# Query projections of a hybrid decoder layer made token-major and turned on TensorE, in place of feature-major by pair of heads

### What is the reference?

```python
D_MODEL, SEQ, HEAD_DIM = 1024, 1024, 64        # 4 heads = 2 pairs in each of 3 kinds of attention
def hybrid_mixer(x, w_in, f_bias, conv_w, w_out, rel_bias):
    proj = x @ w_in
    (sb_q, sb_k, sb_v, dl_q, dl_k, dl_v, fx_q, fx_k, fx_v,
     cv_b, cv_c, cv_h, fx_f) = jnp.split(proj, points, axis=-1)      # 256 columns each, fx_f 4
    out_a = stick_breaking_attention(sb_q, sb_k, sb_v)
    out_b = dilated_window_attention(dl_q, dl_k, dl_v, rel_bias)
    out_c = forgetting_attention(fx_q, fx_k, fx_v, log_f)
    out_d = cv_b * conv3(cv_c * cv_h)
    return concatenate([out_a, out_b, out_c, out_d]) @ w_out
x = layer_norm(ALPHA * x + hybrid_mixer(x))
x = layer_norm(ALPHA * x + (silu(x @ w_gate) * (x @ w_up)) @ w_down)
```

### What does the change do?

The two query steps of a kind become one step, `("q", kind)`: x of the own tokens stands in TensorE, the weights of both pairs move, 256 columns wide, three matmuls for each of 8 chunks. A new step `qrow` copies the result, scaled, to SBUF on ScalarE. A new step `qturn` transposes it in two TensorE operations into the other half of the same bank. From there ScalarE writes the high part and VectorE the low part, for both pairs at once. The query weights are loaded in two halves of four chunks each; the number of loads and their size stay. In kind 0 the turn comes behind the first value tile; in kinds 1 and 2 it takes the place in the list that the second query step had.

```diff
-    shorts = {0: [], 1: [("q", 2), ("q", 3), ("c", 0), ("h", 0), ("b", 0)],
-              2: [("q", 4), ("q", 5), ("c", 1), ("h", 1), ("b", 1)]}
+    shorts = {0: [], 1: [("q", 1), ("qturn", 1), ("c", 0), ("h", 0), ("b", 0)],
+              2: [("q", 2), ("qturn", 2), ("c", 1), ("h", 1), ("b", 1)]}
...
-            s += [("evac", "k", 0, 0), ("evac", "k", 0, 1), ("q", 0), ("evac", "q", 0), ("q", 1)]
+            s += [("evac", "k", 0, 0), ("evac", "k", 0, 1), ("q", 0), ("qrow", 0)]
...
             s.append(("v", kind, t))
+            if kind == 0 and t == 0:
+                s += [("qturn", 0), ("evac", "q", 0)]
...
-                s += [[("evac", "q", 1)], [("evac", "k", 1, 1)], [], []][hd] + [("scan", hd)] * (hd < 3)
+                s += [[], [("evac", "k", 1, 1)], [], []][hd] + [("scan", hd)] * (hd < 3)
...
-        units += [("wk", 2 * kind), ("wq", 2 * kind), ("wq", 2 * kind + 1), ("wk", 2 * kind + 1),
+        units += [("wk", 2 * kind), ("wq", kind, 0), ("wq", kind, 1), ("wk", 2 * kind + 1),
...
# ScalarE
-                        act.wait_ge(q_summed, pr + 1)
+                        act.wait_ge(q_turned, kind + 1)
                         for h in range(2):
                             for rows in (own_rows(h), own_rows(1 - h)):
-                                op = act.activation(q_hi[rows, pr % 2, h, :], bank[own_rows(h), 0:P], ACT.Copy,
-                                                    scale=-SCALE)
+                                op = act.activation(q_hi[rows, :, h, :], by_pairs(bank)[own_rows(h), :, :], ACT.Copy)
...
+                elif what == "qrow":
+                    kind = a[0]
+                    act.wait_ge(done, DONE["q", kind])
+                    if kind:
+
+                        act.wait_ge(q_turned, kind)
+                    act.activation(q_row[:, :], ps[:, BANK["q", kind], 0:2 * P], ACT.Copy, scale=-SCALE)\
+                       .then_inc(q_rowed, 1)
...
# VectorE
-                        chain(dve.tensor_copy(q_part[:, :], bank[:, P:2 * P]))
-                        dve.tensor_tensor(bank[:, 0:P], bank[:, 0:P], q_part[:, :], ALU.add).then_inc(q_summed, 1)
...
-                            op = dve.scalar_tensor_tensor(
-                                out=q_lo[rows, pr % 2, h, :], in0=bank[rows, 0:P], scalar=-SCALE,
-                                in1=q_hi[rows, pr % 2, h, :].bitcast(F32), op0=ALU.mult, op1=ALU.subtract)
+                            op = dve.tensor_tensor(q_lo[rows, :, h, :], by_pairs(bank)[rows, :, :],
+                                                   q_hi[rows, :, h, :].bitcast(F32), ALU.subtract)
...
# TensorE
+                elif what == "q":
+
+                    kind = a[0]
+                    bank_free(st)
+                    for k in range(KC):
+                        if k % 4 == 0:
+                            split_ready(INDEX["wq", kind, k // 4])
+                        op = product(ps[:, BANK[st], 0:2 * P], x_cols(k, slice(OWN, S)),
+                                     chunk(weight("wq", kind, k // 4), k % 4, 2 * P), k == 0, k == KC - 1)
+                    op.then_inc(done, 1)
+
+                elif what == "qturn":
+                    kind = a[0]
+                    pe.wait_ge(q_rowed, kind + 1)
+                    if kind == 0:
+                        pe.wait_ge(consts_ready, 2)
+                    for pair in range(2):
+                        op = pe.transpose(by_pairs(ps[:, BANK["q", kind], :])[:, pair, :],
+                                          q_row[:, pair * P:(pair + 1) * P], ident[:, :])
+                    op.then_inc(q_turned, 1)
```

More of the change, by code:

```diff
@@ L102, in steps_in_order @@
                     short = shorts[kind][after_sub[sub]]
-                    s += [short, ("evac",) + short]
-                    if short == ("q", 2):
+                    s.append(short)
+                    if short[0] == "q":
+                        s.append(("qrow", kind))
+                    else:
+                        s.append(("evac", "q", kind) if short[0] == "qturn" else ("evac",) + short)
+                    if short == ("q", 1):
                         s.append(("scan", 3))
@@ L198, in plan @@
         units += [("ks", k // 2)] * (k % 2 == 0) + x_parts(k)
-    units += [("wq", 0), ("wq", 1), ("wv", 0, 0), ("wv", 0, 1)]
+    units += [("wq", 0, 0), ("wq", 0, 1), ("wv", 0, 0), ("wv", 0, 1)]
     for kind in (1, 2):
         ch = kind - 1
-        units += [("wk", 2 * kind), ("wq", 2 * kind), ("wq", 2 * kind + 1), ("wk", 2 * kind + 1),
+        units += [("wk", 2 * kind), ("wq", kind, 0), ("wq", kind, 1), ("wk", 2 * kind + 1),
                   ("wc", ch), ("wh", ch), ("wb", ch), ("wv", kind, 0), ("wv", kind, 1)]
@@ L218, in plan @@
             used = [("wk", st[1])]
-        elif what in ("q", "c", "h", "b"):
+        elif what in ("c", "h", "b"):
             used = [("w" + what, st[1])]
-        elif what == "v":
-            used = [("wv", st[1], 0), ("wv", st[1], 1)]
+        elif what in ("q", "v"):
+            used = [("w" + what, st[1], 0), ("w" + what, st[1], 1)]
         elif what == "o":
@@ L268, in plan @@
         if at >= 0 and u[:2] != ("wv", 0):
-            while steps[min(at + 1, len(steps) - 1)][0] in ("evac", "silu", "mix", "mixsplit", "scan", "convsplit", "cum", "norm"):
+            while steps[min(at + 1, len(steps) - 1)][0] in ("evac", "qrow", "silu", "mix", "mixsplit", "scan", "convsplit", "cum", "norm"):
                 at += 1
@@ L347 @@
 WITH_HI = [t for t in TASKS if t[0] in "kv"]
-BANK = {("k", 0, 0): 3, ("k", 0, 1): 4, ("q", 0): 0, ("q", 1): 6, ("k", 1, 0): 7, ("k", 1, 1): 5}
+BANK = {("k", 0, 0): 3, ("k", 0, 1): 4, ("q", 0): 0, ("k", 1, 0): 7, ("k", 1, 1): 5}
 BANK.update({("k", 3, 0): 4, ("k", 5, 0): 4})
@@ L364, in task_done, with layer @@
     return DONE[("k",) + t[1:] + (1,) if t[0] == "k" else t]
-def layer(nc, w_start, w_feat, w_v0, w_v, w_out, w_gu, w_down, xt, x_own, seen, blank, f_bias, conv_w, rel_bias,
+def layer(nc, w_start, w_feat, w_q, w_v0, w_v, w_out, w_gu, w_down, xt, x_own, seen, blank, f_bias, conv_w, rel_bias,
           ln1_g, ln1_b, ln2_g, ln2_b, out):
@@ L418, in layer @@
         rel_t = sb(early, "rel_t", [4, BUCKETS])
-        q_part = sb(early, "q_part", [P, P])
+        q_row = sb(early, "q_row", [P, 2 * P])
         conv_wt = sb(early, "conv_wt", [P, 3, 2])
@@ L478, in layer @@
         bias_ready = sem("bias_ready")
-        q_summed, q_hi_done = sem("q_summed"), sem("q_hi_done")
+        q_rowed, q_turned, q_hi_done = sem("q_rowed"), sem("q_turned"), sem("q_hi_done")
         conv_ready, conv_hi, conv_lo = sem("conv_ready"), sem("conv_hi"), sem("conv_lo")
@@ L550, in by_heads, with by_pairs @@
             return values.rearrange("p (a h n) -> p a h n", a=2, h=2)
+        def by_pairs(bank):
+            return bank[:, 2 * P:4 * P].rearrange("p (a n) -> p a n", n=P)
         def by_queries(bank):
@@ L583, in source @@
                     return xt[a[0], :, a[1] * HALF:(a[1] + 1) * HALF] if a[1:] else xt[a[0]]
-                if what in ("wk", "wq"):
-                    return w_feat[6 * (what == "wq") + a[0]]
+                if what == "wk":
+                    return w_feat[a[0]]
+                if what == "wq":
+                    return w_q[a[0], a[1]]
                 if what in ("wb", "wc", "wh"):
-                    return w_feat[12 + 2 * ("wb", "wc", "wh").index(what) + a[0]]
+                    return w_feat[6 + 2 * ("wb", "wc", "wh").index(what) + a[0]]
                 if what == "wv":
@@ L622, in _ @@
                         sp.dma_start(rel_t[:, :], rel_bias).then_inc(rel_loaded, 16)
-                    if UNITS[n] == ("wq", 1):
+                    if UNITS[n] == ("wq", 0, 1):
                         small_loads()
@@ L785, in _ @@
                     elif a[0] == "q":
-                        pr = a[1]
-                        if pr >= 2:
-                            act.wait_ge(z_ready, 4 * (pr // 2))
+                        kind = a[1]
+                        if kind:
+                            act.wait_ge(z_ready, 4 * kind)
                         else:
                             act.wait_ge(consts_ready, 5)
-                        act.wait_ge(q_summed, pr + 1)
+                        act.wait_ge(q_turned, kind + 1)
                         for h in range(2):
                             for rows in (own_rows(h), own_rows(1 - h)):
-                                op = act.activation(q_hi[rows, pr % 2, h, :], bank[own_rows(h), 0:P], ACT.Copy,
-                                                    scale=-SCALE)
+                                op = act.activation(q_hi[rows, :, h, :], by_pairs(bank)[own_rows(h), :, :], ACT.Copy)
                         op.then_inc(q_hi_done, 1)
@@ L969, in _ @@
                     elif a[0] == "q":
-                        pr = a[1]
-                        chain(dve.tensor_copy(q_part[:, :], bank[:, P:2 * P]))
```

(24 more changed lines are left out.)

### What does the profiler show before the change?

One profiled execution on the slowest core, in us unless ns is written; L12 is line 12 of the kernel. 1 busy time (PEld: TensorE's weight loads), 2 busy tenths in 40 slices (PEclk: granted clock), 3 DMA queues, 4 the chain that ended last, 5 costly groups with the idle time before them and its releaser, 6 DMA issues.

```text
span 322.0 us, 5222 instructions; the slowest of 8 cores (318.8 to 322.0 us)
## 1 busy us (share of the span) xinstructions
PE 309.1 (96%) x1904; PEld 270.4 (84%) x1904; DVE 196.2 (61%) x313; ACT 190.0 (59%) x291; POOL 130.0 (40%) x88
## 2 busy tenths in 40 slices
PE   5999999999999999999999998999999999999991
PEld 4788999988989999889889997888888888888880
DVE  1680539436554553245556324567999888888936
ACT  3661695555635842546545636745977778777730
POOL 4885352553867687535513994950000000000000
PEclk9799999999999999999999999999999999999998
DMA  6998451040672521924324587795799999999901
GB/s 156 333 308 290 120 198 42 0 130 2 174 220 76 185 67 56 277 64 133 130 80 178 151 311 221 241 301 218 224 301 321 352 343 338 317 312 347 323 25 65
DMA packets 18770, 63.85 MB, mean 198 GB/s; under 512 B 2480, under 2 KB 2480, under 8 KB 18744
## 3 DMA queue, kind: packets, MB, share of 16 engines
q1 hardware_dynamic: 18744, 63.51, 61.6%
HBM read 62.94 MB, written 0.56 MB: 197 GB/s over the span
## 4 chain that ended last, share of the span: by engine, by line
PE 94%; DVE 3%; DMA 2%; ACT 1%; issue 0%; SPq 0%; DVEq 0%; ACTq 0%
PE ps L1138 25%; PE ps L1140 25%; PE ps L1139 24%; PE ps L1160 5%; PE ps L1304 4%; PE ps L1287 3%; DMA x_raw<-xt 2%; PE ps L1159 2%; PE ps L1256 2%; PE ps L1255 2%; PE ps L1182 1%; PE ps L1366 1%; DVE x_t L951 1%; ACT x_t L768 1%; DVE y L941 0%; DVE y L935 0%
## 5 line engine op out<-in xcount | busy, mean ns | idle before, releaser
L722 POOL TENSOR_TENSOR w_lo<-raw,w_hi 128x1024 fp32r<-128x1024 f32 (+1 forms) x23 | 55.2, 2409 | 35.7 <-ACT w_hi L768 35.6
L1138 PE MATMUL ps<-w_hi,x_t 128*128 128x256 f32 (+1 forms) x192 | 54.5, 284 | 0.0
L1140 PE MATMUL ps<-w_hi,x_t 128*128 128x256 f32 (+1 forms) x192 | 54.0, 281 | 0.0
L1139 PE MATMUL ps<-w_lo,x_t 128*128 128x256 f32 (+1 forms) x192 | 53.8, 280 | 0.0
L1138 PE MATMUL ps<-x_t,w_hi 128*128 128x512 f32 x96 | 39.7, 414 | 2.0 <-DVE x_t L951 2.0
L1140 PE MATMUL ps<-x_t,w_lo 128*128 128x512 f32 x96 | 38.5, 401 | 0.0
L1139 PE MATMUL ps<-x_t,w_hi 128*128 128x512 f32 x96 | 38.3, 399 | 0.0
L768 ACT ACTIVATE w_hi<-raw 128x1024 fp32r<-128x1024 f32 (+1 forms) x29 | 30.1, 1053 | 12.8 <-PE ps L1140 8.9
L1138 PEld LDWEIGHTS ps<-w_hi,x_t 128*128 128x128 f32 x192 | 36.3, 189 | 0.1
L1139 PEld LDWEIGHTS ps<-w_lo,x_t 128*128 128x128 f32 x192 | 36.2, 189 | 0.1
L1140 PEld LDWEIGHTS ps<-w_hi,x_t 128*128 128x128 f32 x192 | 36.1, 188 | 0.0
(11 more groups left out here) (142 smaller groups left out, 724.9 us busy)
## 6 DMA issues: line engine op xcount, KB each, us to landing
raw<-w_gu SPq DMA_DIRECT2D x18, 512.0 KB, 9.8
raw_late<-w_gu SPq DMA_DIRECT2D x17, 512.0 KB, 10.7
raw<-w_feat SPq DMA_DIRECT2D x16, 512.0 KB, 4.3
raw_more<-w_gu SPq DMA_DIRECT2D x9, 512.0 KB, 12.3
raw_more<-w_down SPq DMA_DIRECT2D x9, 512.0 KB, 12.0
raw<-w_out SPq DMA_DIRECT2D x8, 512.0 KB, 3.3
raw<-w_down SPq DMA_DIRECT2D x7, 512.0 KB, 12.8
raw_late<-w_down SPq DMA_DIRECT2D x6, 512.0 KB, 10.6
```

The source lines that it names most:

```text
L722: pool.tensor_tensor(lo, raw, hi.bitcast(F32), ALU.subtract).then_inc(lo_pool, 1)
L1138: pe.matmul(dst, w[0], v[0], start=first, stop=False)
L1139: pe.matmul(dst, w[0], v[1], start=False, stop=False)
L1140: return pe.matmul(dst, w[1], v[0], start=False, stop=last)
```

### How fast was the old version?

| | before |
|---|---|
| median of 3 runs | 322.42 us |
| the profiled execution | 323.84 us, span of its slowest core 322.0 us |
| TensorE busy | 309.1 us (96%) |
| VectorE, ScalarE, GpSimd busy | 196.2, 190.0, 130.0 us |
| chain that ended last | PE 94%, DVE 3%, DMA 2%, ACT 1% |
| TensorE waits over the span | 2.6, 2.0 and 1.1 us, each once |
| DMA | 63.85 MB, mean 198 GB/s |

### Faster or slower?

Change in run time: -0.47%.

The changed kernel took 321.03 us (median of 6 runs; the kernel before 322.26 us, also of 6), ratio 0.9953 with a 95% interval of 0.9932 to 0.9975. One of the six runs, at 339.26 us with two cores at a granted clock of 0.90 in place of 0.99, is left out of the ratio.

The account below looks back on a forecast made before the run. The prediction took TensorE to bound the kernel where the change acts, by matmul count. Kinds 1 and 2 give 1.2 to 1.6 us, kind 0 nothing: 322.4 - 1.4 = 321.0 us, range 319.9 to 322.3.

Parts of the forecast that it names:

- TensorE bounds it, by count and not by width: Query steps: matmuls under 256 columns cost about 0.115 us each whatever their width; TensorE saves 0.6 us a kind, at best 0.8.
- The turn is cheap and hidden: Query steps: two turns add 0.2 to 0.3 us; in kinds 1 and 2 the ScalarE copy is hidden.
- VectorE's saved copy and add are off the path: Query steps: VectorE's saved copy and add do not set the pace; no gain in time was counted for them.
- Kind 0 loses its gain in a new wait: Kind 0, before the first scores: the 0.6 us saved is lost waiting; scores start at 41.9 us, as before.
- the query chain: Kind 0, ScalarE and VectorE: 37.1 + 0.4 + 2.0 + 1.5 + 0.9 = 41.9 us until the first scores could start.
- The way to the other side: Query weights, kinds 1 and 2: GpSimd late for one half, kind 0's wait a microsecond longer; 2 us lost, 323.2 us.
- The sum: Whole kernel: 322.4 - 1.4 = 321.0 us, with 1.2 to 1.6 us from kinds 1 and 2 reaching the end.

### Why was the prediction right in total, and where a step of it was not?

**The main cause.** In the two later kinds of attention TensorE waits nowhere near the query steps (its one wait there, 1.1 us among the last weighted sums, was there before), and the change gives it 26 instructions per kind in place of 32, at 0.11 to 0.12 us each whether they move 128 or 256 columns: in kind 1 the two query products took 3.69 us, the new product takes 2.80 us and its turn 0.22 us. That is the gain. Counted between the scores around them, the two kinds give 0.69 + 0.53 us; the first kind of attention, kind 0, loses 0.3 us, and 0.95 us reach the end. Adding eight 128-column matmuls to each step put 0.9 us back in each of these two kinds, as the count says, and not the 0.47 us that their columns would take.

**TensorE bounds it, by count and not by width.** Right. The forecast was 0.6 us a kind, at best 0.8; the query steps saved 0.67 us in kind 1 and 0.61 us in kind 2. In kind 2 another 0.08 us went in steps that the change does not touch, which was not followed up. What takes the 0.115 us was not isolated. The Trainium skill (TensorE: Matmul & The Clock Gate, LDWEIGHTS) gives a weight load of 128 columns 128 / 1.2 ns, an estimate of 107 ns, whatever the rows. The spacing here, 115 ns for matmuls of 128 and 256 columns mixed, lies near it, but the load records themselves last 188 to 190 ns and overlap, and no run tests the load as the cause. For turns a row of the kernel after speaks against it. Eight turns whose standing operand has only 4 columns (128*4) still start 0.109 us apart:

```profile
112.84 1.03 PE L1305 MATMUL ps<-ident,f_t 128*4 128x128 f32 x8
```

**The turn is cheap and hidden.** Right. It was put at 0.2 to 0.3 us and took 0.22 us. ScalarE's copy of the row (0.38 us) is over 6.8 us before the turn in kind 1.

**VectorE's saved copy and add are off the path.** Right for kinds 1 and 2: with two copies and two additions put back in each of them, every start of scores stood within 0.01 us of the changed kernel. For kind 0 it is not shown. There the queries' low parts are ready only 0.10 us before the scores, so a copy and an addition (0.29 and 0.30 us before the change) would probably have held them up.

**Kind 0 loses its gain in a new wait.** Right that it does, wrong in which wait and in the size. The prediction held the query chain alone to be the limit (keys, the copy of the row and two weight splits on ScalarE, then the high and low parts), with scores at 41.9 us, where they started before. It did not look at the other thing that runs beside the same product: the second half of the value weights, whose slot comes free when the key product ahead of the queries ends. ScalarE's high parts of both halves take 2.04 us and GpSimd's low part of the second 2.52 us; with the start and the hand-over it is done 35.46 - 30.49 = 4.97 us after the first query matmul. The query steps before gave them 3.68 us plus half a value tile, 1.44 us, 5.12 us in all, so they were in time by 0.15 us; the new product gives 2.78 + 1.44 = 4.22 us. TensorE lost the difference, 0.75 us, and 0.15 us in starting again: 0.90 us, what it had saved. The turn then cost 0.21 us and the first scores began 0.21 us later than before, 0.3 us at the second head, where a net zero was forecast.

The query chain was a real limit all the same, hidden right behind the other. With the value weights' low part on VectorE (1.23 us in place of 2.52) the value tile no longer waited, and scores started at 9.41 us after the first query matmul, against 9.65; by the sum of the prediction it would be 41.9 - 32.5 = 9.4 us. With ScalarE's two splits moved behind the query copies as well, they started at 8.80 us, 0.64 us earlier than before the change, and the lead over the changed kernel was 0.86 us at head 11. The ratio to the kernel before was then 0.9937 (0.9915 to 0.9959), too close to 0.9953 for the times alone to show it.

**The way to the other side.** GpSimd was late, but for the values of kind 0 and by 0.6 us of idle time; the queries of kinds 1 and 2, both halves of whose weights are needed earlier, never waited.

**The sum.** 321.0 us was forecast and 321.03 us measured. The measured starts give -0.97 us at head 11 and not the forecast -1.4: kind 0 cost 0.3 us in place of 0, and the other two kinds gave 1.22 us where the sum had 1.4, the middle of its range of 1.2 to 1.6, although it had put one kind at 0.6. The other 0.3 us of the measured difference are not in the stages that the change touches, and are smaller than the uncertainty of the ratio (0.9932 to 0.9975), so part of the close agreement is chance.

### What carries over to other kernels?

Where TensorE runs without a gap, with a new standing operand for each matmul and float32 moving operands of 128 to 256 columns as here, count instructions, not columns: choose the operand that stands so that fewer and wider matmuls do the work, and pay for a turn if it costs less than the matmuls saved. When a step on the bounding engine gets shorter, list everything that was started at the same moment and was to be ready behind it, and compare each with the shorter time: here two limits stood 0.24 us apart (scores at 9.65 and at 9.41 us after the first query matmul), and taking away one gave 0.24 us, both 0.85 us.

### What was not expected of the hardware?

A 128-column matmul among 256-column ones is followed after 0.06 us, and the next one then takes 0.17 us to give way, so that the pair costs 0.23 us, like two wide ones; this is from the kernel with eight narrow matmuls added to each query step. In a row of matmuls the short distance behind a narrow one is no sign that it was cheap.

Where the queries' low parts ended 0.10 us before TensorE came to the first scores (40.04 and 40.14 us in the changed kernel), the first matmul of 512 columns lasts 0.47 us and the next starts 0.31 us behind it. Before, with the low parts ready 0.57 us ahead, it was 0.40 and 0.23 us. That is 0.08 us that no view lists as idle time, and the scores of the second head start 0.08 us further behind; it was not tried what makes it.
